# Eight-core inference step: the blocks behind decode attention joined into one, the two projections into one that is loaded early

## The diff under test

Seven edits; the rest is renaming.

1. `hT2` and the weight buffer `Wb` of the projection are allocated before the first stage, and the first stage's `W_kv`, `W_mk` and `hbf` become parts of `hT2`, `W_mv` becomes `Wb`. As soon as the last product with each is done, GpSimd loads the first two weight groups into `Wb` and SP the nine row tiles into `hT2`.
2. `planB` is appended to `planA`: one projection of 18 groups.
3. Prompt attention takes its tiles in the order `TI` = 0, 2, 4, 6, 7, 5, 3, 1. All indices of order stay i; only the operands of a tile use `TI[i]`.
4. Decode attention's GpSimd list begins with four loads, the first half of `w_out`, into `WoA`.
5. Mix, decode states, prompt states and output projection become one block. GpSimd loads the other half (`WoB`) first, and does both products of the mix. The jobs go tile by tile: for the first three tiles first the two column groups in `WoA`, then the other two; after that all four groups of one tile. `ML_T` becomes a ring of three (`MLR`), the residual rows `ypre` too: a tile's residual is loaded when the tile three before it has been stored. Norm and store of a tile follow its last job.
6. The steps of the decode states are put between the adds on VectorE, and the turns of the prompt states between jobs on TensorE.
7. `QB` and `KB` are bfloat16 instead of float32, `ctmp` of the state update has eight slots in use instead of one.

```diff
@@ first stage
+            Wb = sb("Wba", [128, 2, NCH, 512], BF16, pjm, "right")
+            hT2 = sb("hT2a", [128, NT2, NCH, 128], BF16, pjm, "right")
+            hflat = hT2[:].rearrange("p t c q -> p (t c q)")
-                W_kv = sb("W_kv", [128, NCH, 512], BF16, p1)
-                W_mv = sb("W_mv", [128, NCH, 1024], BF16, p1)
-                W_mk = sb("W_mk", [128, NCH, 512], BF16, p1)
+                W_kv = hflat[:, 0:8192].rearrange("p (c n) -> p c n", n=512)
+                W_mk = hflat[:, 8192:16384].rearrange("p (c n) -> p c n", n=512)
+                hbf = hflat[:, 16384:16384 + D]
@@ SP, behind the loop over the tiles
+                        w.wait_ge(kv_mm, NT1)
+                        for t in range(4):
+                            pj_h.then_inc(e.dma_start(out=hT2[:, t, :, :], in_=h_scr[t]), 16)
+                        w.wait_ge(mk_mm, NT1)
+                        for t in range(4, NOWN):
+                            pj_h.then_inc(e.dma_start(out=hT2[:, t, :, :], in_=h_scr[t]), 16)
+                        w.wait_ge(h_out, 16 * NT2)
+                        pj_h.then_inc(e.dma_start(out=hT2[:, T8, :, :], in_=h_scr[T8]), 16)
                         w.wait_ge(hml_w, 4 * NOWN)
@@ GpSimd
                         for g in range(LASTG + 1):
+                            if g == LASTG:
+                                for k in range(2):
+                                    w.wait_ge(mv_mm, 2 * NT1 - 1 + k)
...
+                                        pj_w[k].then_inc(e.dma_start(out=Wb[:, k, cs, :], in_=w_in_v[:, cs, first_blocks[k]:first_blocks[k] + 512]), 16)
                             w.wait_ge(col_w, 2 * g + 1)
@@ project(): GpSimd skips the first two groups, SP loads no rows
-                            for hh in range(2):
+                            for hh in range(2 if g >= 2 else 0):
...
-                        for t in range(NT2):
-                            h_in.then_inc(e.dma_start(out=hT2[:, t, :, :], in_=h_scr[t]), 16)
@@ planA gets planB's nine groups
+                             ("tok8", C_MQ, 512, "MQS", 0, None), ("tok8", C_MK, 512, "MKS", 0, None),
+                             ("tok8", C_MV, 512, "MVS", 0, None), ("tok8", C_MV + 512, 512, "MVS", 512, None), ("tok8", C_MI, 8, "GS", 0, None),
+                             ("tok", C_MO, 512, "MOZ", 0, AF.Sigmoid), ("tok", C_MO + 512, 512, "MOZ", 512, AF.Sigmoid),
+                             ("tok", C_MZ, 512, "ztmp", 0, AF.Silu), ("tok", C_MZ + 512, 512, "ztmp", 512, AF.Silu)]
@@ prompt attention
-                    NKB = [4 * i + 4 for i in range(NOWN)]
+                    TI = (0, 2, 4, 6, 7, 5, 3, 1)
+                    NKB = [4 * t + 4 for t in TI]
@@ decode attention, GpSimd, ahead of everything else
+                            for g in range(2):
+                                for hh2 in range(2):
+                                    cs = slice(hh2 * 8, hh2 * 8 + 8)
+                                    wo_in[0].then_inc(e.dma_start(out=WoA[:, g, cs, :], in_=w_out_v[:, cs, g * 512:(g + 1) * 512]), 16)
@@ the joined block, order of jobs
+        JOBS = ([(t, g) for t in range(3) for g in (0, 1)] + [(t, g) for t in range(3) for g in (2, 3)] +
+                [(t, g) for t in range(3, NT2) for g in range(4)])
@@ the joined block, SP
...
+                mln_in.then_inc(e.dma_start(out=mlnw_bc[:], in_=mlnorm_w.partition_broadcast(128)), 16)
+                for t in range(2):
+                    hm_in[t].then_inc(e.dma_start(out=hml[:, t, :], in_=hml_scr[t]), 16)
+                for t in range(3):
+                    y_in[t].then_inc(e.dma_start(out=ypre[:, t, :], in_=xrows2(t)), 16)
+                st_in.then_inc(e.dma_start(out=CS[:], in_=st_C.rearrange("s h (a p) d -> p (s h a) d", p=128)), 16)
+                f_in.then_inc(e.dma_start(out=fnw_bc[:], in_=fnorm_w.partition_broadcast(128)), 16)
+                for t in range(2, 5):
+                    w.wait_ge(mix_w, t - 1)
+                    hm_in[t % 2].then_inc(e.dma_start(out=hml[:, t % 2, :], in_=hml_scr[t]), 16)
@@ the joined block, GpSimd
...
+                def mix(t):
+                    w.wait_ge(hm_in[t % 2], 16 * (t // 2 + 1))
+                    hm_w.then_inc(e.tensor_tensor(hml[:, t % 2, :], hml[:, t % 2, :], mlnw_bc[:], op=ALU.mult))
+                    w.wait_ge(hm_w, t + 1)
+                    w.wait_ge(mx_mm, t)
+                    mix_w.then_inc(e.tensor_tensor(mixml[:], hml[:, t % 2, :], MOZ[:, t, :], op=ALU.mult))
@@ the joined block, TensorE
...
+                turn(0)
+                small_rows()
+                for n, (t, g) in enumerate(JOBS):
+                    if g == 0:
+                        if t + 1 < NOWN:
+                            turn(t + 1)
...
+                    w.wait_ge(wo_in[g // 2], 64)
+                    w.wait_ge(yp_w, n - 3)
...
+                    if n == 3:
+                        rows_out(0, 4)
+                    elif n == 5:
+                        rows_out(4, 8)
+                    elif n == 7:
+                        factors()
+                    elif (t, g) == (6, 1):
+                        norms()
+                    elif g == 3 and 4 <= t < NOWN:
+                        state(t - 4)
@@ the joined block, ScalarE
...
+                turned(0)
+                small_rows()
+                gates()
+                turned(1)
+                rows_out(0, 4)
+                turned(2)
+                rows_out(4, 8)
...
+                for t in range(NT2):
+                    squares(t)
+                    if 4 <= t < NOWN:
+                        state(t - 4)
+                    if 3 <= t + 2 < NOWN:
+                        turned(t + 2)
@@ the joined block, VectorE
...
+                gates()
+                for n, (t, g) in enumerate(JOBS):
+                    add(n)
+                    if n == 1:
+                        factors()
+                        normaliser()
+                    elif n == 3:
+                        products(0)
+                        products(1)
+                    elif n == 6:
+                        products(2)
+                        products(3)
+                        rows()
+                    elif (t, g) == (2, 3):
+                        for u in range(3):
+                            norm(u)
+                    elif t >= 3 and g == 3:
+                        norm(t)
+                    elif 3 <= t < 7 and g == 1:
+                        states(t - 3)
```

717 lines of the change are left out of this document (347 added, 370 removed).

## The program it belongs to

```python
h = RMSNorm(x, norm_w)                        # (2, 4096, 2048) prompt rows, 32 decode rows
p = h @ w_in                                  # 7768 columns: aq ak av iq ik iw az mq mk mv mi mf mo mz
# prompt sparse attention: index scores, the 256 best keys of each row, softmax over them
score = sum_h relu(qi_h . ki) * wi_h
att   = softmax(q . k * 128**-0.5 over top-256(score)) . v
# decode rows: the same over a paged cache of 16384 keys and one new key
# mLSTM: chunked scan for the prompt, one step for the decode rows
C_new = a * C + w * v k^T ;  h_ml = num / max(|den|, exp(-m))
a  = att * silu(az)
mo = RMSNorm_head(h_ml) * ml_norm_w * sigmoid(mo) * silu(mz)
x  = x + concat(a, mo) @ w_out
y  = RMSNorm(x, final_norm_w)
```

## The kernel as it stood

| | us |
|---|---|
| median of 3 runs | 2674.51 (2674.34 to 2688.99) |
| the profiled execution | 2669.79 |
| its span on the slowest core (2) | 2668.1 |
| spans of the eight cores | 2611.6 to 2668.1 |
| PE, DVE, ACT, POOL busy on core 2 | 1726.7, 1086.1, 869.2, 251.1 |

### One profiled run, no edit

The page is one execution under the profiler, slowest core; times in us unless marked ns, Lnnn a source line. Parts: engine busy times, 40 slices in busy tenths (PEclk is TensorE's granted clock), DMA queues, the critical chain, the costliest instruction groups (busy, mean ns, idle before and its releaser), DMA issues. The chain is left out here.

```text
span 2668.1 us, 29948 instructions; the slowest of 8 cores (2611.6 to 2668.1 us)
## 1 busy us (share of the span) xinstructions
PE 1726.7 (65%) x10429; PEld 797.5 (30%) x10562; DVE 1086.1 (41%) x1889; ACT 869.2 (33%) x1375; POOL 251.1 (9%) x222
## 2 busy tenths in 40 slices
PE   2589989989985599656667776464312138921295
PEld 1244444444443255311112222123312113410142
DVE  1134234334334010068899998602566300025014
ACT  1133233243232001168888994242100001111003
POOL 2000100100101000001000000001023210330000
PEclk9788787787787799858899999896555568955698
DMA  9611111122110644300000000004200295131833
GB/s 167 104 47 62 52 68 56 45 68 68 48 55 37 134 64 64 42 1 1 1 1 1 1 1 1 0 0 82 49 3 8 65 154 88 32 95 40 220 64 142
DMA packets 90572, 148.73 MB, mean 56 GB/s; under 512 B 17065, under 2 KB 75825, under 8 KB 82618
## 3 DMA queue, kind: packets, MB, share of 16 engines
q0 software_dynamic: 64464, 60.54, 15.8%
q1 hardware_dynamic: 25962, 86.27, 9.6%
HBM read 183.96 MB, written 23.35 MB: 78 GB/s over the span
## 5 line engine op out<-in xcount | busy, mean ns | idle before, releaser
L1093 DVE TENSOR_SCALAR_CACHE_REDUCE mbias<-acc,sm 128x512 bf16<-128x512 f32 (+7 forms) x144 | 376.2, 2613 | 17.9 <-DVE sm L1095 0.7
L976 ACT ACTIVATE Rb<-pq 128x1024 bf16<-128x1024 f32 x288 | 287.4, 1043 | 21.1 <-PE pq L919 15.4
L397 PE MATMUL pq<-W_mv,hT 128*128 128x512 bf16 x1023 | 265.2, 419 | 27.0 <-DMA W_mv<-w_in 26.8
L989 ACT ACTIVATE PT<-pq 128x512 bf16<-128x512 f32 x288 | 175.3, 609 | 173.6 <-PE pq L930 170.5
L751 PE MATMUL pq<-hT2a,Wba 128*128 128x512 bf16 (+1 forms) x1152 | 194.0, 332 | 39.3 <-DMA Wba<-w_in 39.3
L929 PE MATMUL pq<-QT,KTI 128*128 128x512 bf16 x254 | 101.5, 399 | 149.6 <-ACT PT L989 92.6
L760 PE MATMUL pq<-Wbb,hT2b 128*128 128x512 bf16 (+1 forms) x642 | 148.3, 392 | 72.9 <-DMA Wbb<-w_in 72.1
L560 DVE CAST Vaug<-pq 128x512 bf16<-128x512 f32 x64 | 44.3, 693 | 328.6 <-PE pq L397 328.6
L397 PEld LDWEIGHTS pq<-W_mv,hT 128*128 128x128 bf16 x1024 | 108.0, 106 | 170.2 <-issue 125.8
L414 PE MATMUL pq<-W_kv,hT 128*128 128x512 bf16 x481 | 127.1, 423 | 20.0 <-DMA W_kv<-w_in 17.6
L751 PEld LDWEIGHTS pq<-hT2a,Wba 128*128 128x128 bf16 x1152 | 98.1, 99 | 135.2 <-issue 48.1
(11 more groups left out here) (370 smaller groups left out, 2336.5 us busy)
## 6 DMA issues: line engine op xcount, KB each, us to landing
xt<-xk SPq DMA_DIRECT2D x32, 1024.0 KB, 5.9
Wbb<-w_in POOLq DMA_DIRECT2D x16, 1024.0 KB, 15.4
Wba<-w_in POOLq DMA_DIRECT2D x14, 1024.0 KB, 14.9
ypre<-xk SPq DMA_DIRECT2D x8, 1024.0 KB, 18.9
Wbo<-w_out POOLq DMA_DIRECT2D x8, 1024.0 KB, 24.0
y_out<-ypre SPq DMA_DIRECT2D x8, 1024.0 KB
h_scr<-hT SPq DMA_DIRECT2D x9, 512.0 KB, 2.7
hT2a<-h_scr SPq DMA_DIRECT2D x9, 512.0 KB, 12.9
```

The source lines that it names most:

```text
L397: ins = e.matmul(PB[4][:], lhsT=hT[:, T % 2, c, :], rhs=W_mv[:, c, q * 512:(q + 1) * 512], start=(c == 0), stop=(c == NCH - 1))
L976: relu_w.then_inc(e.activation(Rb[:, (U // 4) % 2, p % 4, :], PQ[U % 2][:], AF.Relu))
L989: eb_w.then_inc(e.activation(PT[:, F % 4, :], PB[5][:, 0:512], AF.Exp, scale=SC_ATT))
L1093: step(e.tensor_scalar(mbias[ab][:, 0:NK], A, sm[:, 3:4], 0.0, op0=ALU.is_ge, op1=ALU.add, accum_out=sm[:, 4:5]))
```

## A guess before measuring

No engine bounds the whole, so it summed by stage: projection -55, prompt attention -38, decode attention +15, joined stage -108, together -186 us. Span 2668 became 2482, a median run 2488; range 2440 to 2556.

## Timing with the edit

The kernel now needs 5.8% less time.

The ratio of the changed kernel to the kernel before is 0.9425, 95% interval 0.9372 to 0.9479. With the 2677.45 us that the kernel before took here (median of four), that is 2523 us, 154 us fewer; the forecast was 2488 us, 186 fewer. The median of the four runs shown is higher, 2550.36 us (2522.91 to 2632.69), because in three of them one die ran at a lowered clock; the ratio leaves these out. The profiled execution took 2522.91 us, its slowest core 2521.4.

The account below looks back on a forecast made before the run.

Parts of the forecast that it names:

- Early loads: Projection start: weights and row tiles load while the first stage ends; wait 34 to 2 us, 32 saved.
- Thin groups: Second part of the projection: five thin groups stay paced by weights; 200.7 us instead of 223.4, 22.7 saved.
- Tile order: Prompt attention: the new order ends with 16 key steps instead of 64; 38 us saved, between 30 and 47.
- Decode attention: First gather waits behind four weight loads in GpSimd's queue; 15 us lost, between 0 and 28.
- Joined stage: Mix, states and output projection in one block: 218 us instead of 326.3, 108 saved; ends 175 and 250.
- job 2: Joined stage: waits for the third row tile behind 7.5 MB of loads, so starts at 46 us.
- Rival B: Joined stage: clock stays near 0.51, 36 jobs of 6.9 us cost 124 more; 2588 us, chance 0.10 not given, 0.06.
- Rival A: Projection and another dense stretch: granted clock 0.77 without the rest, some 60 us more; 2548 us, chance 0.10.
- Rival C: Decode attention and joined stage: gathers not delayed, third row tile's job 20 us sooner; 2453 us, chance 0.15.
- D: Projection start: the early loads land no sooner than before; 2520 us, chance 0.05.
- E: Whole projection: granted clock falls to the lower level, +337 us, slower than before; 2826 us, chance 0.02.
- F: Whole kernel: several small misses at once, giving no change; chance 0.02.

Follow-up runs that it names:

- the repetition: The changed kernel run and profiled once more with no edit; ratio 0.9493 to the kernel before, profiled run 2464.16 us.
- e4: The changed kernel with the four output-weight loads moved behind decode attention's eight gathers; ratio 0.9373 to the kernel before.
- e9: The changed kernel again, no edit, on another chip for comparison; ratio 0.9422 to the kernel before, 2463.5 us.

## Afterwards

### Why the prediction came out as it did

The direction and the mechanisms were right in each stage. The size was 186 us forecast and 150 to 154 measured; at full clock on every core the misses are small ones of the same sign, and by the table and the forecast's lengths they are 5 + 6 + 7 + 4 + 11 = 33 us.

- **Early loads, "The wait shrinks from 34 to 2 us: 32 saved".** Measured 27. The step that failed is the overlap: the forecast looked for what GpSimd's issues delay and found nothing, but the loads outlast the first stage, its last store on SP lands some 4 us later, and its end moves by 6.
- **Thin groups, "a lone pair needs 17 us from issue to use".** On the slowest core TensorE waited 18.6 and 19.4 us for the two lone pairs, whose way from issue to use was 19.1 and 19.2. But 17 was the value of one core: in the repetition the waits of the eight cores are 13 to 20 us, 17 in the middle, so the price holds for a middle core and is 2 us short on the slowest. Counted from the projection's first matmul, the medians of the repetition have the first lone pair used at 244 us (forecast 240; the pair was released later than worked out) and the first thick group started at 306 (forecast 300): that is the 6 us at full clock. In the first profile it is 18, where 7 are the lowered clock's.
- **Tile order, 38 saved.** 31. The order of the bounds came out as worked out: in the first profile VectorE's wait for the last pairs among tile 7's key steps ends at 1801.1, and 1622 + 178.2 = 1800.2 was the forecast for the end of these steps; the phases behind it take 166 us to the end of the stage where 161 were worked out. The low end of the stated 30 to 47 was nearer.
- **Decode attention, +15.** +19. The weights' loads did stand ahead of the gather; the first transposes come 19 us later where 17 were worked out, and the shorter second wait that was to give back 2 us did not: from the first piece to the eighth the transposes take 51 us, 49 before.
- **Joined stage, 218 us.** 229 at full clock. Job 0, the 7 us ahead of job 12 and the end (9.4 us behind the last job) came within 1 us or a few; the term that was too small is job 2, forecast at 46 us and found at 54 (52.5 in the middle of the repetition's cores). Its row tile was to land 38 us into the stage, 29 by the rate plus 4 and 5 that no row shows; it landed at 48, since it is not issued at all while SP is held by an issue for 29 us, and not just queued behind the bytes. The state transposes took 22 us in the repetition where 19 were worked out, the first wait 8.7, and make up most of the rest. Rival B is out: the granted clock was 0.77 over the stage and 0.84 in the repetition, against 0.51 in the blocks before.
- **Rival A, the clock.** It happened in small: some 7 us each in the projection and the joined stage of core 2 in the first profile, where 60 were priced. On other chips it was absent in the repetition and in most other profiles, and came again in two (e4, e9). Neither the profile of the kernel before nor that with the tile order alone has it in the projections or the output projection; whether the change invites it stays open. The Trainium skill (TensorE: Matmul & The Clock Gate, Part 1) was cited there for a current limit, which by that page lowers a whole die. The first profile's 0.78 in dense matmuls agrees with a limit, but not with the die: at the end of the joined stage cores 2 and 3 had 0.78 and 0.81 while cores 0 and 1 had 0.94. The repetition, with the same matmuls on all eight cores, shows none of it.
- Rival C's kinder queues did not occur: the gathers waited in full. D did not occur either, but 5 of its 32 us did, as said. E and F are out.

No single step failed by much. What failed five times is that an overlap was counted as whole: loads beside the first stage, key steps beside selections, states and rows beside the first jobs each stick out by 4 to 11 us, and a forecast that adds such terms should lean to the slow side.

### What to carry to other kernels

When blocks are joined, write down for each engine and queue what now stands ahead of the first instruction that others need: here a load of weights ahead of a gather cost 19 us, rows behind states 16, and one copy or transpose at the wrong place in ScalarE's list 22, together more than a third of the 150 us that the change won. When one wait is removed and the time does not move (the row order alone), look for a second one that ends at the same moment before giving the idea up. A thin group that is paced by its weights costs least where a long one runs while it loads: only the list's order changed, and 28 us went.

### What the runs showed of the hardware that was not expected

- An issue can hold its engine: SP needed 29.06 us for one DMA instruction, where the others of that list took 0.3 to 1.0. It stood behind 6.5 MB of issued transfers, but bytes alone do not do it: in the output projection before, SP issued ten transfers of 1 MB one behind the other in 5.3 us. In every profile the held issue is the one right behind the 2 MB of decode states: 4.9 to 5.5 us by core in the kernel before and with the tile order alone, where the states were alone in the queue, 21.5 to 31.6 for the final norm weights in the changed kernel's order, 11.8 to 16.4 for the third residual tile in the runs with SP's new order. No run changed the transfer of the states, so what in it holds SP stays open.
- Some VectorE instructions of 4x4 elements took 2 us instead of 0.15 while GpSimd multiplied. VectorE's timeline in the joined stage, and GpSimd's:

```profile
2334.01 0.15 DVE L1834 TENSOR_TENSOR sc<-sc 4x4 f32<-4x4 f32 x1
2334.26 1.97 DVE L1835 TENSOR_TENSOR sc<-sc 4x4 f32<-4x4 f32 x1
2336.34 2.21 DVE L1836 TENSOR_SCALAR sc<-sc 4x4 f32<-4x4 f32 x1
2338.64 0.15 DVE L1837 TENSOR_TENSOR sc<-sc 4x4 f32<-4x4 f32 x1
```

```profile
2334.10 2.12 POOL L1617 TENSOR_TENSOR mixml<-hml,MOZ 128x1024 bf16<-128x1024 f32 x1 [0.20 <-POOL hml L1614]
2336.18 2.35 POOL L1614 TENSOR_TENSOR hml<-hml,mlnw_bc 128x1024 f32<-128x1024 f32 x1
```

  Each ends with a GpSimd product: 2336.23 beside 2336.22, and 2338.55 beside 2338.53. The Trainium skill (SBUF — State Buffer, Who interferes with whom) says that a VectorE instruction with two SBUF inputs contends with a GpSimd instruction that reads SBUF, and that the pair of ports is locked for the whole instruction; the row of L1835, with two such inputs, agrees. The TENSOR_SCALAR has one tensor and a constant, so this statement does not cover it, and it took as long. The forecast had bounded it by GpSimd's side, which here lost little.
- The same load takes different times on the cores of one run. For the lone pair of the second projection TensorE waited 17.20 us in the earlier trace rows, and 14.5 to 19.3 on the eight cores of that profile; in the run with the tile order alone it waited 14.0 to 20.1 at the same place. So a price read from one core can be 2 to 3 us off on the core that sets the time: on the slowest core the changed kernel's lone pairs were waited for 18.6 and 19.4 us in the first profile, 18.9 and 19.9 in the repetition. That the cores' loads slow each other was not tested; the spread was as wide with all eight cores entering their first projection within 6 us of each other (tile order alone) as with the dies 17 to 51 us apart (the profile of the earlier trace rows).
